# Partial sums of a result group: plain transposes and a VectorE reduction in place of products with a 0/1 matrix

## What was changed

Each 128-column block of the copied group is turned by a transpose, with the identity as the other operand and no sum; a block's result is now 128 columns in PSUM (four parts of 32 tokens; 96 where a group has three parts) in place of 32. VectorE reads the four parts with a strided view whose innermost axis is the part and adds them with a reduction. Where a gate, a bias or a residual follows, the sum goes to SBUF first (`mt`, or `gates` itself) and a second VectorE operation does the rest; before, one operation read PSUM directly.

```diff
         def t_block(n):
-            nb = GROUPS[n][4] // P
-            return psT[n % 2][:, 0:nb * OWN].rearrange("p (b t) -> p b t", t=OWN)
+            nb, rows = GROUPS[n][4] // P, rows_of(n)
+            return psT[n % 2][:, 0:nb * rows].rearrange("p (b k t) -> p b t k", b=nb, t=OWN)
...
             def take(n):
...
+                def summed_to(out_):
+                    return dve.tensor_reduce(out_, parts, AX.X, ALU.add)
                 if fam == "a":
-                    last = dve.tensor_copy(aT[:, four, :], t)
+                    last = summed_to(aT[:, four, :])
...
-                elif fam == "g":
-                    last = dve.tensor_tensor(gates[:, four, :], t, bc(vec[:, V_GATE + KQ * g:V_GATE + KQ * g + KQ], 2, [P, KQ, OWN]), ALU.add)
...
+                elif fam == "g":
+                    link(summed_to(gates[:, four, :]))
+                    last = dve.tensor_tensor(gates[:, four, :], gates[:, four, :],
+                                             bc(vec[:, V_GATE + KQ * g:V_GATE + KQ * g + KQ], 2, [P, KQ, OWN]), ALU.add)
                 elif fam in ("lru", "mem", "diff"):
...
+                    dve.wait_ge(taken, n)
+                    link(summed_to(mt[:, :, :]))
                     dve.wait_ge(sig_made, 3 if fam == "mem" else 2)
                     if fam == "lru":
-                        last = dve.tensor_tensor(merged[:, four, :], t, gate, ALU.mult)
+                        last = dve.tensor_tensor(merged[:, four, :], mt[:, :, :], gate, ALU.mult)
                     else:
-                        dve.wait_ge(taken, n)
-                        link(dve.tensor_tensor(mt[:, :, :], t, gate, ALU.mult))
+                        link(dve.tensor_tensor(mt[:, :, :], mt[:, :, :], gate, ALU.mult))
                         last = dve.tensor_tensor(merged[:, four, :], merged[:, four, :], mt[:, :, :], ALU.add)
-                elif fam == "out":
-                    last = dve.scalar_tensor_tensor(pre[:, four, :], xoT[:, four, :], ALPHA, t, ALU.mult, ALU.add)
                 else:
-                    last = dve.tensor_copy(qp[:, four, :], t)
+                    dve.wait_ge(taken, n)
+                    link(summed_to(mt[:, :, :]))
+                    last = dve.scalar_tensor_tensor(pre[:, four, :], xoT[:, four, :], ALPHA, mt[:, :, :], ALU.mult, ALU.add)
                 last.then_inc(taken, 1)
...
             def fold_turn(n):
...
-                nb = GROUPS[n][4] // P
+                nb, rows = GROUPS[n][4] // P, rows_of(n)
                 for b in range(nb):
-                    last = pe.matmul(psT[n % 2][:, b * OWN:(b + 1) * OWN], quarters_[0:rows_of(n), n % 3, b * P:(b + 1) * P],
-                                     fold[0:rows_of(n), :],
-                                     start=True, stop=True)
+                    last = pe.transpose(psT[n % 2][:, b * rows:(b + 1) * rows], quarters_[0:rows, n % 3, b * P:(b + 1) * P],
+                                        ident[0:rows, 0:rows])
                 last.then_inc(folded, 1)
```

More of the change, by code:

```diff
@@ L670, in take @@
                 fam, g, _, _, _ = GROUPS[n]
-                t = t_block(n)
+                parts = t_block(n)
                 four = slice(KQ * g, KQ * g + KQ)
                 dve.wait_ge(folded, n + 1)
+                def summed_to(out_):
+                    return dve.tensor_reduce(out_, parts, AX.X, ALU.add)
                 if fam == "a":
-                    last = dve.tensor_copy(aT[:, four, :], t)
+                    last = summed_to(aT[:, four, :])
                 elif fam == "q":
-                    last = dve.tensor_copy(qT[:, four, :], t)
+                    last = summed_to(qT[:, four, :])
                 elif fam == "mq":
-                    last = dve.tensor_copy(mqT[:, four, :], t)
-                elif fam == "g":
-                    last = dve.tensor_tensor(gates[:, four, :], t, bc(vec[:, V_GATE + KQ * g:V_GATE + KQ * g + KQ], 2, [P, KQ, OWN]), ALU.add)
+                    last = summed_to(mqT[:, four, :])
                 elif fam == "mk":
@@ L686, in take @@
                         dve.wait_ge(summed, KT // 2)
-                    last = dve.tensor_copy(padq[:, :].rearrange("p (k h t) -> p k h t", h=MEM_HEADS, t=OWN)[:, KQ * cg:KQ * cg + KQ, h, :], t)
+                    last = summed_to(padq[:, :].rearrange("p (k h t) -> p k h t", h=MEM_HEADS, t=OWN)[:, KQ * cg:KQ * cg + KQ, h, :])
                 elif fam == "mv":
-                    last = dve.tensor_copy(brm[:, MC * g:MC * g + MC, :], t)
+                    last = summed_to(brm[:, MC * g:MC * g + MC, :])
                 elif fam == "v":
-                    last = dve.tensor_copy(oT[:, 2 * g:2 * g + 2, :], t)
+                    last = summed_to(oT[:, 2 * g:2 * g + 2, :])
+                elif fam == "wq":
+                    last = summed_to(qp[:, four, :])
+                elif fam == "g":
+                    link(summed_to(gates[:, four, :]))
+                    last = dve.tensor_tensor(gates[:, four, :], gates[:, four, :],
+                                             bc(vec[:, V_GATE + KQ * g:V_GATE + KQ * g + KQ], 2, [P, KQ, OWN]), ALU.add)
                 elif fam in ("lru", "mem", "diff"):
```

## The computation

```python
z = x @ w_in
a_gate_in, a_x, d_q, d_k, d_v, m_q, g = split_columns(z, IN_SPLITS)
xc = centred_depthwise_conv(a_x, conv_w, conv_b)
h = rg_lru_direction(xc, ...forward...) + rg_lru_direction(xc, ...reverse...)
br_a = gelu(a_gate_in) * h
br_d = diff_attention(rotary(d_q), rotary(d_k), d_v, lam, lam_init, diff_subln)
mkv = mem @ w_mem_kv
br_m = memory_attention(m_q, mk, mv)
gates = sigmoid(g + b_gate)
merged = gates[0] * (br_a @ w_lru) + gates[1] * (br_d @ w_diff) + gates[2] * (br_m @ w_mem)
x = layer_norm(ALPHA * x + merged @ w_out)
x = layer_norm(ALPHA * x + peer_ffn(x))      # top 16 of 128 x 128 experts per head, 8 heads
```

## The kernel as it stood

| | |
|---|---|
| time, median of 3 runs | 995.78 us (995.23 to 996.25) |
| the profiled execution: span of its slowest core | 1000.8 us |
| spans of the 8 cores in it | 992.6 to 1000.8 us |
| busy in it: PE, PEld, DVE, ACT, POOL | 765.4, 426.0, 285.6, 170.1, 106.2 us |
| read from HBM | 328.66 MB, 329 GB/s over the span |

### Profiler output for the unedited kernel

How to read it: one execution, slowest core, us unless ns; L and a number is a source line. 1 busy time by engine, 2 the same in 40 slices (tenths; PEclk the granted TensorE clock), 3 DMA queues, 4 the chain that set the end, 5 groups by cost and what they waited for, 6 DMA issues and landing times.

```text
span 1000.8 us, 10160 instructions; the slowest of 8 cores (992.6 to 1000.8 us)
## 1 busy us (share of the span) xinstructions
PE 765.4 (76%) x4208; PEld 426.0 (43%) x4208; DVE 285.6 (29%) x594; ACT 170.1 (17%) x321; POOL 106.2 (11%) x121
## 2 busy tenths in 40 slices
PE   2898989899999999999999987677676554333333
PEld 0555655656576667667666553122123120000000
DVE  3042334233424222111112212000003357444443
ACT  1134243414324101120000121000001010000001
POOL 1002120212012000000000000000000424332200
PEclk9999999988888899988888799555557655555555
DMA  9999999999999999998799999999999999999995
GB/s 285 342 344 341 332 344 345 334 341 343 335 346 336 347 329 347 342 335 272 209 318 343 348 310 339 347 343 338 340 344 342 338 340 338 343 334 343 341 341 195
DMA packets 47037, 329.59 MB, mean 329 GB/s; under 512 B 5232, under 2 KB 5392, under 8 KB 10768
## 3 DMA queue, kind: packets, MB, share of 16 engines
q1 hardware_dynamic: 37584, 261.64, 77.4%
q0 software_dynamic: 9216, 67.11, 19.5%
q10 hardware_dynamic: 192, 0.19, 0.1%
HBM read 328.66 MB, written 0.26 MB: 329 GB/s over the span
## 4 chain that ended last, share of the span: by engine, by line
DMA 49%; PE 43%; DVE 4%; issue 1%; SPq 1%; ACT 1%; POOL 0%; POOLq 0%; ACTq 0%; DVEq 0%
PE ps L898 18%; PE ps L932 12%; DMA raw<-in_v,idx 7%; DMA raw<-in_u,idx 7%; DMA raw<-in_w_out 7%; DMA raw<-in_w_a 7%; DMA raw<-in_w_ax 6%; DMA raw<-in_w_mq 6%; PE ps L943 5%; DMA raw<-in_w_wq 4%; DMA raw<-in_w_diff 3%; DMA raw<-in_w_mem 3%; PE ps L1059 2%; DVE raw L870 1%; PE ps L959 1%
## 5 line engine op out<-in xcount | busy, mean ns | idle before, releaser
L898 PE MATMUL ps<-xT,raw 128*128 128x256 f32 x1024 | 260.1, 419 | 14.4 <-DMA raw<-in_w_ax 14.4
L898 PEld LDWEIGHTS ps<-xT,raw 128*128 128x128 f32 x1024 | 213.3, 211 | 74.0 <-DMA raw<-in_w_ax 25.5
L1117 PE MATMUL ps<-raw,smat 128*32 128x512 f32 x256 | 61.9, 1060 | 118.9 <-DMA raw<-in_v,idx 101.2
L932 PE MATMUL ps<-raw,xoT 128*32 128x512 f32 x736 | 109.7, 668 | 21.0 <-DMA raw<-in_w_mq 15.7
L943 PEld LDWEIGHTS ps<-fold,quarters_ 128*128 128x128 f32 (+1 forms) x528 | 78.3, 227 | 60.7 <-issue 51.8
L417 ACT ACTIVATE quarters_<-ps 128x512 f32<-128x512 f32 (+3 forms) x71 | 39.7, 564 | 327.2 <-PE ps L932 327.2
L870 DVE SCALAR_TENSOR_TENSOR raw<-raw,ps 128x2048 f32<-128x2048 f32 x32 | 73.1, 2286 | 75.1 <-DMA raw<-in_u,idx 70.8
L943 PE MATMUL ps<-fold,quarters_ 128*128 128x32 f32 (+1 forms) x528 | 84.3, 309 | 2.9 <-ACT quarters_ L417 2.9
L1117 PEld LDWEIGHTS ps<-raw,smat 128*32 128x32 f32 x256 | 6.6, 140 | 171.4 <-DMA raw<-in_v,idx 144.9
L932 PE MATMUL ps<-raw,merged 128*32 128x512 f32 x256 | 52.1, 919 | 31.4 <-DMA raw<-in_w_out 15.1
L400 POOL DMA_INDIRECT raw<-in_u,idx x32 | 30.1, 942 | 375.8 <-DVE idx L755 334.4
(11 more groups left out here) (227 smaller groups left out, 575.2 us busy)
## 6 DMA issues: line engine op xcount, KB each, us to landing
raw<-in_w_g SPq DMA_DIRECT2D x48, 1024.0 KB, 31.6
raw<-in_w_ax SPq DMA_DIRECT2D x16, 1024.0 KB, 32.2
raw<-in_w_a SPq DMA_DIRECT2D x16, 1024.0 KB, 32.6
raw<-in_w_k SPq DMA_DIRECT2D x16, 1024.0 KB, 23.2
raw<-in_w_q SPq DMA_DIRECT2D x16, 1024.0 KB, 26.9
raw<-in_w_lru SPq DMA_DIRECT2D x16, 1024.0 KB, 24.5
raw<-in_w_v SPq DMA_DIRECT2D x16, 1024.0 KB, 10.9
raw<-in_w_diff SPq DMA_DIRECT2D x16, 1024.0 KB, 33.7
```

Source lines behind the costliest of these rows:

```text
L898: last = pe.matmul(psW[w % 2][:, 0:TOK], weights[:, k, :], xT[:, k, :], start=k == 0, stop=k == KT - 1)
L932: last = pe.matmul(ps[GROUPS[e][3]][OWN * k:OWN * (k + 1), 0:c.stop - c.start], stationary(fam, of, j, k), weights[:, k, c], start=first, ...
L1117: last = pe.matmul(ps[BANK_N[0]][c * OWN:(c + 1) * OWN, :], smat[:, n % 2, :], raw[m % RAW][:, c * WIDE:(c + 1) * WIDE], start=n == 0, sto ...
```

## Forecast, written ahead of the run

Weight transfers at 340 GB/s were taken as the bound, broken only by a TensorE backlog stall from 450 to 525 us. Winning 12 of its 16.4 us, with VectorE's cost mostly hidden, gave 984 us, between 978 and 992.

## Measured

The kernel needs nearly the same time, 0.36% less.

The changed kernel takes 992.27 us, the kernel before 995.78 us (medians of 15 runs each on one chip): a ratio of 0.9964, 95% interval 0.9952 to 0.9976, or 3.5 us. That is the direction of the forecast and under a third of its size: 984 us, with 978 as the low and 992 as the high end, had been forecast.

What follows compares the result with a forecast made beforehand.

Steps and rivals of the forecast that it cites:

- TensorE's backlog makes the stall: From 450 to 525 us, TensorE falls behind until thirteen buffers are full and loads wait for a product; 16.4 us lost.
- 12 us of the stall can be taken off the median time: From 450 to 525 us, most of the 16.4 us stall goes: 12 us won, for a time of 984 us.
- a stall of 16.4 us: Three 25 us slices from 450 to 525 us lose 4.6, 9.9 and 1.9 us against 340 GB/s.
- a part of the stall to remain: From 450 to 525 us, some of the 16.4 us stays, since the backlog still comes near the full buffers.
- The price of a turn: On TensorE, 1.19 us per four-block turn becomes 0.53 us; from 209 to 450 us, 31.0 us becomes 13.8 us.
- VectorE's longer takes are hidden: VectorE pays 0.4 us a group, some 0.3 more with gate or residual; hidden except a microsecond around layer norm.
- nothing more can be had behind the stall: Once the 450 to 525 us stall is relieved, transfers are the limit again; no gain beyond the 12 us.

## Looking back

### Why the forecast had the right way and the wrong size

The main cause of the measured outcome: the time is that of moving the weights, and the change wins only where a core's transfers had stalled. On the chip of the comparison the eight cores fell to 206 to 270 GB/s between 475 and 500 us before the change and kept 295 to 342 after it; from 25 to 425 us and behind the stall the transfers ran at about 340 GB/s before and after. How much stall there is goes with the TensorE clock that a core is granted, and by the medians what the change ends of it is worth 3.5 us (995.78 to 992.27 us), not 12.

**That TensorE's backlog makes the stall: right.** With every turn (a product with the 0/1 matrix) issued twice, and nothing else changed, all cores stalled, down to 225 to 257 GB/s between 475 and 500 us, and the kernel took 1028.67 us or more against 1005.79. In one execution of the unchanged kernel, the two cores at a clock of 0.85 and 0.86 between 200 and 425 us stalled (247 and 267 GB/s), and the six at 0.95 to 0.97 didn't (332 to 334).

**That 12 us of the stall can be taken off the median time: wrong, and the step that failed.** The forecast read a stall of 16.4 us off the transfer rates of the slowest core (core 5) of one profiled execution, with a span of 1000.8 us, counted 12 us of it as won, and subtracted them from a median time of 995.78 us, whose slowest span must have been near 993.9. Two things were wrong with that. The execution was not an ordinary one: 6.9 us of that core's span weren't in the median. And a loss that is counted from rates is not all won when the stall goes. Core 7 of the same execution, first before and then after the change:

```profile
core 7: us, PE busy (x) PEld busy (x) DVE busy (x) ACT busy (x) POOL busy (x), PEclk, DMA share, GB/s
450.00:475.00 25.00, 24.46 (x146) 17.98 (x139) 4.85 (x16) 2.67 (x5) 0.00 (x0) 0.81 0.93 322
475.00:500.00 25.00, 25.00 (x134) 17.06 (x134) 2.38 (x7) 1.69 (x3) 0.00 (x0) 0.81 0.83 270
500.00:525.00 25.00, 25.00 (x138) 16.79 (x137) 4.70 (x14) 0.98 (x2) 0.00 (x0) 0.81 0.96 321
```

```profile
450.00:475.00 25.00, 25.00 (x146) 19.63 (x144) 3.07 (x8) 2.88 (x5) 0.00 (x0) 0.91 1.00 337
475.00:500.00 25.00, 25.00 (x160) 15.86 (x162) 7.47 (x21) 0.98 (x2) 0.00 (x0) 0.92 1.01 341
500.00:525.00 25.00, 23.22 (x146) 14.63 (x138) 9.65 (x26) 3.03 (x10) 0.00 (x0) 0.96 1.00 336
```

By the forecast's count (what the rates fall short of 340 GB/s) it lost 7.9 us before and 0.4 after, but its span fell by 3.7 us, from 992.6 to 988.9. All eight cores won less than their rates gave back, by 0.8 to 6.2 us. Where the rest goes isn't shown; on core 7 the gathers of expert rows began 5.2 us earlier after the change (770.70 us, before 775.94), and yet the last chunk of weights landed at 789.0 us, before at 788.8. On core 5 the span fell by 12.0 us, just what had been forecast, but that is luck. The forecast expected a part of the stall to remain; by its count only 0.4 of the 16.4 us remained, some 4 us of the rest never reached the span, and the clock of that core was higher after the change (0.93 against 0.86 from 200 to 425 us), so that not all of the 12.0 need be the change's.

**The price of a turn: too low for the new one.** The forecast set four transposes at 0.53 us against 1.19 us, from transposes elsewhere in the kernel, at a clock near 0.81. They cost 0.68 us at the lower clock and 0.59 us at the full one, where the old turn cost 1.19 and 1.01. A turn wins 0.51 or 0.42 us, not 0.66, and the 26 turns between 209 and 450 us win 11 to 13 us, not 17. With half the weights moved, so that TensorE binds, the change was worth 20 us, and brought the last wide product forward by 17.9 us; with all weights moved it was worth 3.5.

**That VectorE's longer takes are hidden: borne out within the noise.** The reductions took 0.69 us each as forecast. With VectorE's part of the change alone, and TensorE's work as before, the ratio was 1.0017 (0.9998 to 1.0035): no loss that is clear of noise, on a chip where the traced execution had no stall.

**That nothing more can be had behind the stall: right.** With three of four transposes left out, the changed kernel was no faster than the kernel before on a chip where no stall was seen (ratio 1.0028, 1.0011 to 1.0045). Why it was 2.4 us slower stays open.

The bound itself is the rate at which the weights arrive. The profiled executions of three chips showed 340, 339 and 336 GB/s per core from 200 to 425 us with all eight cores reading, and the kernel before took 995.78, 992.52 and 1005.79 us on them. The Trainium skill, HBM Reference (Specifications), says that the two cores of a memory domain share its bandwidth and gives about 358 GB/s for each; the rates here lie 5 to 6% below that figure, and it is they that set the times here.

Three things stay open: the part of the counted stall that isn't won, as said, and two more. No trace shows why the clock is 0.81 in one execution and 1.00 in another at the same work. And the cores of an ordinary execution of the kernel before were not traced on the chip of the comparison, so that its smaller stall there is inferred from the spans and times, not seen.

### What to carry to other kernels

A loss that is read from one execution must be taken off that execution's own span, and its share in the median asked for separately: here the profiled span was 5 us above the median time, which said that it held a loss that most runs don't have. Look at all cores before sizing a stall, since one execution can hold cores with and without it, and compare their spans: a core that lost 7.9 us by its transfer rates won only 3.7 when the stall went. Where transfers are the bound, work that is taken off another engine is worth only the stall that it ends, however much the engine itself gains: 20 us with half the bytes, 3.5 with all of them.

### What the runs showed of the hardware

TensorE's granted clock differed between cores of one execution at the same work: 0.85 and 0.86 on cores 4 and 5, 0.95 to 0.97 on the six others, from 200 to 425 us. And between the profiled executions of three chips, one each: from 475 to 500 us, with the same work for TensorE, 0.81 on all eight cores of one chip and 1.00 on those of two others. A transpose of 128 columns left one record where a float32 product left two, and four of them took 0.59 us at full clock, 0.15 us each, in place of 0.13 us for each of the eight records of the products.
